# First projection of a hybrid encoder layer: one plain float32 matmul per product in place of three on split operands, and the newest convolution tap taken from the product's bank on ScalarE

## The chip, the cores and the metric

The kernel runs on one core of one Trainium2 chip. The metric is the device time of one execution in microseconds; lower is better. Engines are named as in the profile: PE is TensorE's matmul side, PEld its weight load, DVE VectorE, ACT ScalarE, POOL GpSimd, SP the queue from which this kernel issues its DMAs.

## The reference

One layer of an encoder, on 4096 prompt frames and 8 streams of 16 sample frames (one more tile of 128 rows). The change lies in the first 1536 columns of the input projection and the causal convolution of width 4 behind them:

```python
xn = rms_norm(h, ln_g)                     # D_MODEL = 1024
proj = xn @ w_in
qkv_a, a_raw, b_raw, z_a, q_b, k_b, v_b, z_b = jnp.split(proj, split_at, axis=-1)   # qkv_a: 1536 columns
xcat = jnp.concatenate([conv0, qkv_a], axis=1)
conv = sum(xcat[:, j:j + t] * conv_w[j] for j in range(CONV_W))                     # CONV_W = 4
new_conv = xcat[:, xcat.shape[1] - (CONV_W - 1):]
conv = jax.nn.silu(conv)
```

Then come l2 norms of queries and keys, a gated delta rule, band attention for the other columns, an output projection and an embedding gate. All arrays are float32.

## The kernel before

The program is a row of phases with a barrier of all engines between them: `project_a` (names `a_`), `project_b` (`b_`), the delta rule (`d_`, for the samples `e_`), attention (`f_`, `g_`) and `combine` (`h_`). Only `project_a` changes.

`project_a` walks over 16 blocks of two row tiles (256 tokens); the middle one, block 8, has a third tile, the sample rows, and so 384 columns. In a block it makes 12 groups `g` of 128 output channels. A group is one product: a PSUM bank `psG[g % 4]` [128 channels x 256 tokens], summed over KT = 8 slices of the contraction. It comes out transposed, channels on partitions. `matmul3` makes each slice of three matmuls on operands of type float32r: high weights by high activations (L88), high by low (L89), low by high (L90); high is a rounded copy and low the rest. So a product is 24 matmuls.

The operands: SP loads the weights in 32 pieces of [128 x 384] into 7 staging slots that share memory with the second `act` buffer; ACT makes the high part (`hi_part`, L458), DVE and POOL by turns the low part (`lo_part`, L265), and SP waits for those before it fills a slot again. Half of the pieces are split ahead of block 0, half between its first groups. The activations: ACT squares and scales a tile (L442, L446), PE transposes it into `psT` (L560), DVE multiplies it with the norm's gain into `x_full` (L662), ACT takes the high part (L453), DVE the low part (L668). Two of these per block, for the tiles of the next block, after groups 3 and 8 (the low parts after groups 4 and 9; the middle block's third tile after groups 10 and 11). `x_full` is also written to DRAM for `project_b` (`spill`) and feeds a small plain float32 product of 32 columns for the gates (`gate_product`, L585).

After a product ACT copies the bank to `raw` (L513), POOL puts the last 3 tokens of the block before ahead of it (L405, L408), and DVE makes the convolution: a tensor_scalar for the oldest tap (L682), then three scalar_tensor_tensor (L685); ACT follows with the SiLU (L462), one group late. PE may write bank `g % 4` again when `raw` of four groups ago was copied (`evac`). In the first groups of the next block PE also multiplies keys and queries (`keys_queries`, L600), which ACT copies out (`take_kq`, L469) to buffers that SP stores. The order on each engine is the one written out in the loops over `g`.

A block of the products starts at PE with the wait for its last tile's low part:

```python
pe.wait_ge(lo_ok, own[-1] + 1)
```

Of the kernel before, what the change touches and what calls it, by code (L numbers as in the profile page):

```python
# [25 lines left out]
F32 = mybir.dt.float32  # L26
# [5 lines left out]
P = 128  # L32
# [82 lines left out]
def project_a(nc, d, s):  # L115
# [13 lines left out]
    RING, SLOTS = 6, 7  # L129
    CUTS = [0, 3 * P, 6 * P, 9 * P, QKV]  # L130
    PIECES = [(k, CUTS[i], CUTS[i + 1]) for i in range(4) for k in range(KT)]
    WIDEST = max(b - a for k, a, b in PIECES)
    HALVES = len(PIECES) // 2
    with ExitStack() as stack:
        ph = Phase(nc, stack)
        w_hi = ph.sb("a_w_hi", [P, KT, QKV], F32R)
        w_lo = ph.sb("a_w_lo", [P, KT, QKV], F32R)
        x_raw = [ph.sb(f"a_x{i}", [P, D]) for i in range(2)]
        squares = ph.sb("a_squares", [P, D], mybir.dt.bfloat16)
        x_full = [ph.sb(f"a_x_full{i}", [P, KT, P]) for i in range(2)]  # L140
# [27 lines left out]
        w, c = na, u  # L168
        nx, rx, g_, bden = sp_, c, ln_w, w
# [14 lines left out]
        w_in = [ph.sem(f"a_w_in{i}") for i in range(SLOTS)]  # L184
        w_hi_ok = ph.sem("a_w_hi_ok")
        w_lo_v = ph.sem("a_w_lo_v")
        w_lo_g = ph.sem("a_w_lo_g")
# [7 lines left out]
        hi_ok = ph.sem("a_hi_ok")  # L195
        lo_ok = ph.sem("a_lo_ok")
# [3 lines left out]
        halo_ok = ph.sem("a_halo_ok")  # L200
        conv = ph.sem("a_conv")
# [16 lines left out]

        stage = [act[1][:, :, :].rearrange("p g n -> p (g n)")[:, i * WIDEST:(i + 1) * WIDEST] for i in range(SLOTS)]

# [35 lines left out]
        def weights_ready(eng, upto):  # L256

            eng.wait_ge(w_lo_v, (upto + 1) // 2)
            if upto > 1:
                eng.wait_ge(w_lo_g, upto // 2)  # L260

        def lo_part(eng, m, done):
            k, a, b = PIECES[m]
            eng.wait_ge(w_hi_ok, m + 1)
            eng.tensor_tensor(w_lo[:, k, a:b], stage[m % SLOTS][:, 0:b - a], w_hi[:, k, a:b].bitcast(F32),  # L265
                              ALU.subtract).then_inc(done, 1)
# [4 lines left out]
        def _(sp):  # L271
# [6 lines left out]
            def spill(t):  # L278
                sp.wait_ge(full_ok, t + 1)
                sp.dma_start(d.xT[order[t]], x_full[t % 2][:, :, :]).then_inc(spilled[t % 2], 16)  # L280
# [98 lines left out]
        def _(pool):  # L379
# [17 lines left out]
            def halos(b, g):  # L397
# [3 lines left out]
                if n >= RING:  # L401
                    pool.wait_ge(conv, TAPS * (n - RING + 1))
# [16 lines left out]
            for i in range(HALVES // 2):  # L419
                lo_part(pool, 2 * i + 1, w_lo_g)  # L420
            for b in range(BLOCKS):
                ahead = list(tiles_of(b + 1))
                for g in range(G):
                    halos(b, g)
                    if b == 0 and g < HALVES // 2:
                        lo_part(pool, HALVES + 2 * g + 1, w_lo_g)
# [10 lines left out]
        def _(e):  # L437
# [10 lines left out]
            def split_hi(t):  # L448
                b, a = place(t)
                e.wait_ge(full_ok, t + 1)  # L450
                if b >= 2:
                    e.wait_ge(grp_ok, G * (b - 1))
                e.activation(xT_hi[b % 2][:, :, a * P:(a + 1) * P], x_full[t % 2][:, :, :], ACT.Copy).then_inc(hi_ok, 1)  # L453

            def hi_part(m):
                k, a, b = PIECES[m]
                e.wait_ge(w_in[m % SLOTS], 16 * (m // SLOTS + 1))
                e.activation(w_hi[:, k, a:b], stage[m % SLOTS][:, 0:b - a], ACT.Copy).then_inc(w_hi_ok, 1)  # L458

            def conv_silu(b, g):  # L460
                e.wait_ge(conv, TAPS * (G * b + g + 1))
                e.activation(act[b % 2][:, g, :], act[b % 2][:, g, :], ACT.Silu).then_inc(silu, 1)  # L462
# [2937 lines left out]
```

## Time and profile before

| | us |
|---|---|
| median of 3 runs | 3681.2 |
| the runs | 3675.8, 3681.2, 3689.9 |
| span of the profiled execution | 3678.1 |
| PE busy in the span | 3394.7 (92%) |
| DVE busy | 2181.8 (59%) |
| ACT busy | 1388.4 (38%) |
| POOL busy | 979.1 (27%) |
| first and last product of `project_a` start | 26.3 and about 747 |

The span is counted from the first to the last instruction; 3.1 us lie between it and the median of the runs. A PE row's length runs from a matmul's start to the end that the profile models for it, and neighbours overlap; the rate of PE is read from the distance of two starts, not from that length. "x16" counts records. A wait in brackets is idle time of the engine ahead of the row, with what ended it.

### The profile page before, as it was taken

How to read it: one execution, taken by the hardware profiler on the slowest of the kernel's cores; microseconds unless marked ns; L12 is line 12 of the kernel's file. 1: busy time of each engine (PE TensorE's matmuls, PEld its weight loads, DVE VectorE, ACT ScalarE, POOL GpSimd, SP SyncE). 2: the span in 40 equal slices, each digit the busy share in tenths (PEclk: the TensorE clock that was granted, in tenths of full speed). 3: DMA queues.
4: the chain of work that ended last, by engine and by line, in shares of the span. 5: the costliest groups of instructions: out<-in, count | busy, mean ns of one | idle time of the engine just before them, and what ended most of it. 6: DMA issues, size and time to landing. Idle time of an engine off the chain costs nothing. (4 is left out here: it accounts for less than half of the span.)

```text
span 3678.1 us, 69025 instructions
## 1 busy us (share of the span) xinstructions
PE 3394.7 (92%) x26606; PEld 2899.7 (79%) x26606; DVE 2181.8 (59%) x4410; ACT 1388.4 (38%) x2650; POOL 979.1 (27%) x1281
## 2 busy tenths in 40 slices
PE   7999999969998999998787567999997999999998
PEld 6999899957877888886777455888885888888887
DVE  7777687747987968761556455666664322323332
ACT  5555455533223323211555324666663111111111
POOL 3222122228996644400666400000000000000000
PEclk9999999979999999998999788999998999999999
DMA  5433333345337453434765543222225121212121
GB/s 157 116 105 105 107 108 112 89 149 152 127 103 227 133 158 103 123 105 142 250 209 191 135 139 124 73 76 85 73 70 175 56 74 56 69 60 68 61 69 36
DMA packets 320478, 420.06 MB, mean 114 GB/s; under 512 B 189923, under 2 KB 212739, under 8 KB 315574
## 3 DMA queue, kind: packets, MB, share of 16 engines
q1 hardware_dynamic: 320190, 416.17, 36.7%
q8 instruction: 187, 3.06, 0.3%
q14 instruction: 101, 0.83, 0.1%
HBM read 259.25 MB, written 159.46 MB: 114 GB/s over the span
## 5 line engine op out<-in xcount | busy, mean ns | idle before, releaser
L88 PE MATMUL b_psP<-b_w_hi,b_xT_hi 128*128 128x512 f32 x1320 | 518.9, 393 | 38.5 <-DVE b_xT_lo L1319 21.8
L89 PE MATMUL b_psP<-b_w_lo,b_xT_hi 128*128 128x512 f32 x1320 | 516.8, 391 | 0.0
L90 PE MATMUL b_psP<-b_w_hi,b_xT_lo 128*128 128x512 f32 x1320 | 516.5, 391 | 0.0
L88 PE MATMUL a_psG<-a_xT_hi,a_w_hi 128*128 128x256 f32 (+1 forms) x1536 | 453.6, 295 | 21.0 <-DVE a_xT_lo L668 19.5
L89 PE MATMUL a_psG<-a_xT_lo,a_w_hi 128*128 128x256 f32 (+1 forms) x1536 | 441.3, 287 | 0.0
L90 PE MATMUL a_psG<-a_xT_hi,a_w_lo 128*128 128x256 f32 (+1 forms) x1536 | 440.6, 287 | 0.0
L88 PEld LDWEIGHTS a_psG<-a_xT_hi,a_w_hi 128*128 128x128 f32 x1536 | 294.9, 192 | 42.6 <-DVE a_xT_lo L668 23.5
L88 PEld LDWEIGHTS b_psP<-b_w_hi,b_xT_hi 128*128 128x128 f32 x1320 | 249.8, 189 | 97.7 <-DVE b_xT_lo L1319 45.6
L685 DVE SCALAR_TENSOR_TENSOR a_act<-a_raw,a_taps,a_act 128x256 f32<-128x256 f32 x576 | 289.1, 502 | 20.6
L89 PEld LDWEIGHTS a_psG<-a_xT_lo,a_w_hi 128*128 128x128 f32 x1536 | 295.3, 192 | 0.0
L90 PEld LDWEIGHTS a_psG<-a_xT_hi,a_w_lo 128*128 128x128 f32 x1536 | 295.3, 192 | 0.0
L90 PEld LDWEIGHTS b_psP<-b_w_hi,b_xT_lo 128*128 128x128 f32 x1320 | 249.6, 189 | 52.3
L89 PEld LDWEIGHTS b_psP<-b_w_lo,b_xT_hi 128*128 128x128 f32 x1320 | 249.8, 189 | 51.6
L2652 DVE CUSTOM_DVE_ANT_0 f_neg<-f_score,f_bias 128x640 f32<-128x640 f32 (+4 forms) x256 | 192.4, 780 | 82.4 <-PE f_score L2552 52.7
L3143 POOL TENSOR_SCALAR h_var<-h_ssq 128x1 f32<-128x1 f32 x33 | 6.3, 190 | 866.4 <-ACT h_squares L3175 866.4
L88 PE MATMUL h_psH<-h_w_hi,h_mT_hi 128*128 128x512 f32 x528 | 209.4, 397 | 5.0 <-DVE h_w_lo L107 5.0
L1036 DVE TENSOR_TENSOR b_tmp_v<-b_M,b_col_v 128x62 f32<-128x62 f32 (+28 forms) x464 | 207.0, 489 | 3.7
L2471 ACT ACTIVATE f_prob<-f_neg,f_low 128x640 f32<-128x640 f32 (+4 forms) x256 | 201.2, 788 | 17.9 <-DVE f_low L2652 17.9
L408 POOL COPY a_halo<-a_raw 128x3 f32<-128x3 f32 x192 | 74.0, 386 | 502.0 <-ACT a_raw L513 500.6
L1282 ACT ACTIVATE b_rows<-b_psP 128x512 f32<-128x512 f32 x99 | 59.3, 599 | 390.6 <-PE b_psP L90 382.8
L90 PE MATMUL h_psH<-h_w_hi,h_mT_lo 128*128 128x512 f32 x528 | 206.6, 391 | 0.0
L89 PE MATMUL h_psH<-h_w_lo,h_mT_hi 128*128 128x512 f32 x528 | 206.5, 391 | 0.0
(368 smaller groups left out, 7493.7 us busy)
## 6 DMA issues: line engine op xcount, KB each, us to landing
rows_b<-b_rows SPq DMA_DIRECT2D x165, 256.0 KB, 2.1
b_x_full<-xT SPq DMA_DIRECT2D x78, 512.0 KB, 4.3
qkvB<-a_act SPq DMA_DIRECT2D x16, 1536.0 KB, 5.4
d_conv_T<-qkvB SPq DMA_DIRECT2D x16, 1536.0 KB, 10.7
xT<-a_x_full SPq DMA_DIRECT2D x33, 512.0 KB, 3.6
h_mixed<-mixed SPq DMA_DIRECT2D x33, 512.0 KB, 4.0
out<-h_y SPq DMA_DIRECT2D x33, 512.0 KB, 2.9
a_x<-in_x_prompt SPq DMA_DIRECT2D x32, 512.0 KB, 4.4
```

Source lines behind the costliest of these rows:

```text
L88: nc.tensor.matmul(out, x_hi, w_hi, start=first, stop=False)
L89: nc.tensor.matmul(out, x_hi, w_lo, start=False, stop=False)
L90: return nc.tensor.matmul(out, x_lo, w_hi, start=False, stop=last)
L408: pool.tensor_copy(halo[:, g, :], x[:, N:]).then_inc(halo_ok, 1)
L685: v.scalar_tensor_tensor(out, x[:, j:j + N], taps[:, j, g:g + 1], out, ALU.mult, ALU.add).then_inc(conv, 1)
L1036: eng.tensor_tensor(t, U[:, c0:c1, j:j + 1].to_broadcast([P, c1 - c0, L]), factor.unsqueeze(1).to_broadcast([P, c1 - c0, L]), ALU.mult).th ...
L1282: e.activation(rows[u % ROWS][:, :], psP[u % BANKS][:, :], ACT.Copy if seg == V else ACT.Silu).then_inc(taken, 1)
L2471: e.activation(prob[h % 4][:, 0:n], neg[h % 2][:, 0:n], ACT.Exp, scale=-1.0, bias=low[a.b][:, h:h + 1], accum_out=total[a.b][:, h:h + 1]). ...
L2652: v.tensor_tensor_reduce(neg[h % 2][:, 0:n], score[h % 2][:, 0:n], bias[:, h, KEYS - n:], -1.0 / ROOT, BIG, ALU.add, ALU.min, low[a.b][:, ...
L3143: g.tensor_scalar(var[:, :], ssq[:, :], 1.0 / D, EPS, ALU.mult, ALU.add).then_inc(e_var, 1)
```

## The change

Each product is now 8 plain float32 matmuls on `w` and `xT`, which are whole float32 tiles. The split operands, the staging slots, and all instructions that made high and low parts are gone. SP loads the weights straight into `w`, one semaphore per piece, without waits. `full` writes the normalised tile straight into `xT[b % 2]`, from which the products, the gate product and the spill read; the spill's source now lies in runs of 128 elements. It waits for the block two before to be through with the buffer.

The newest tap of the convolution (index 3) is made by ACT from the bank, as a copy with a scale per channel, into `act`; DVE adds the other three taps onto it. The DVE chain has three instructions instead of four. A bank is free when ACT has read it twice (`newest`, in place of `evac`). The waits on the `act` buffer (stored, keys and queries made, squares made) move with the first write from DVE to ACT.

```diff
-        w_hi = ph.sb("a_w_hi", [P, KT, QKV], F32R)
-        w_lo = ph.sb("a_w_lo", [P, KT, QKV], F32R)
+        w = ph.sb("a_w", [P, KT, QKV])
-        xT_hi = [ph.sb(f"a_xT_hi{i}", [P, KT, room[i]], F32R) for i in range(2)]
-        xT_lo = [ph.sb(f"a_xT_lo{i}", [P, KT, room[i]], F32R) for i in range(2)]
+        xT = [ph.sb(f"a_xT{i}", [P, KT, room[i]]) for i in range(2)]
...
             for m, (k, a, b) in enumerate(PIECES):
-                if m >= SLOTS:
-                    weights_ready(sp, m - SLOTS + 1)
-                sp.dma_start(stage[m % SLOTS][:, 0:b - a], d.w_in[k * P:(k + 1) * P, a:b]).then_inc(w_in[m % SLOTS], 16)
+                sp.dma_start(w[:, k, a:b], d.w_in[k * P:(k + 1) * P, a:b]).then_inc(w_in[m], 16)
...
+            def newest_tap(b, g):
+
+                if b >= 2 and g == 0:
+                    e.wait_ge(stored[b % 2], 16 * (b // 2))
+                    e.wait_ge(kq_ps, 4 * (b - 1))
+                    e.wait_ge(qsq_ok, b - 1)
+                e.activation(act[b % 2][:, g, :], psG[g % 4][:, 0:N], ACT.Copy, scale=taps[:, HALO, g:g + 1]).then_inc(newest, 1)
...
                     e.activation(raw[n % RING][:, HALO:], psG[g % 4][:, 0:N], ACT.Copy).then_inc(evac, 1)
+                    newest_tap(b, g)
                     if g >= 1:
                         conv_silu(b, g - 1)
-                    if b == 0 and g < HALVES // 2:
-                        hi_part(HALVES + 2 * g)
-                        hi_part(HALVES + 2 * g + 1)
...
             def product(out, cols, b, n, first):
                 for k in range(KT):
                     if first is not None:
-                        weights_ready(pe, first + k + 1)
-                    last = matmul3(nc, out, w_hi[:, k, cols], w_lo[:, k, cols], xT_hi[b % 2][:, k, 0:n],
-                                   xT_lo[b % 2][:, k, 0:n], k == 0, k == KT - 1)
+                        pe.wait_ge(w_in[first + k], 16)
+                    last = nc.tensor.matmul(out, w[:, k, cols], xT[b % 2][:, k, 0:n], start=k == 0, stop=k == KT - 1)
                 return last
...
-                pe.wait_ge(lo_ok, own[-1] + 1)
+                pe.wait_ge(full_ok, own[-1] + 1)
                 for g in range(G):
                     if G * b + g >= 4:
-                        pe.wait_ge(evac, G * b + g - 3)
+                        pe.wait_ge(newest, G * b + g - 3)
...
             def full(t):
                 v.wait_ge(xT_ps, t + 1)
-                if t >= 2:
-                    v.wait_ge(spilled[t % 2], 16 * (t // 2))
-                    v.wait_ge(lo_ok, t - 1)
-                    v.wait_ge(ab_ok, t - 1)
-                v.tensor_tensor(x_full[t % 2][:, :, :], psT[:, :].rearrange("p (k n) -> p k n", k=KT),
+                b, a = place(t)
+                if b >= 2:
+                    v.wait_ge(grp_ok, G * (b - 1))
+                    for old in tiles_of(b - 2):
+                        v.wait_ge(spilled[old % 2], 16 * (old // 2 + 1))
+                    v.wait_ge(ab_ok, tiles_of(b - 2)[-1] + 1)
+                v.tensor_tensor(normalised(t), psT[:, :].rearrange("p (k n) -> p k n", k=KT),
                                 lnT[:, :].unsqueeze(2).to_broadcast([P, KT, P]), ALU.mult).then_inc(full_ok, 1)
...
             def convolve(b, g):
...
-                if b >= 2 and g == 0:
-                    v.wait_ge(stored[b % 2], 16 * (b // 2))
-                    v.wait_ge(kq_ps, 4 * (b - 1))
-                    v.wait_ge(qsq_ok, b - 1)
                 out = act[b % 2][:, g, :]
-                done = TAPS * n
-                v.tensor_scalar(out, x[:, 0:N], taps[:, 0, g:g + 1], None, ALU.mult).then_inc(conv, 1)
-                for j in range(1, TAPS):
-                    v.wait_ge(conv, done + j)
+                v.wait_ge(newest, n + 1)
+                for j in range(HALO):
+                    if j:
+                        v.wait_ge(conv, HALO * n + j)
                     v.scalar_tensor_tensor(out, x[:, j:j + N], taps[:, j, g:g + 1], out, ALU.mult, ALU.add).then_inc(conv, 1)
```

On PE, block 0: in the kernel before, the last slice of group 2 and the first of group 3 stand around the gate product of both tiles (L585).

```order
L88 MATMUL a_psG2<-a_xT_hi0,a_w_hi 128x256
L89 MATMUL a_psG2<-a_xT_lo0,a_w_hi 128x256
L90 MATMUL a_psG2<-a_xT_hi0,a_w_lo 128x256
L585 MATMUL a_psAB<-a_x_full0,a_w_ab 32x128 x8
L585 MATMUL a_psAB<-a_x_full1,a_w_ab 32x128 x8
L88 MATMUL a_psG3<-a_xT_hi0,a_w_hi 128x256
L89 MATMUL a_psG3<-a_xT_lo0,a_w_hi 128x256
L90 MATMUL a_psG3<-a_xT_hi0,a_w_lo 128x256
```

The same place in the changed kernel, with the transposes of the next block's first tile (L516) behind group 3:

```order
L523 MATMUL a_psG1<-a_xT0,a_w 128x256 x8
L523 MATMUL a_psG2<-a_xT0,a_w 128x256 x8
L540 MATMUL a_psAB<-a_xT0,a_w_ab 32x128 x16
L523 MATMUL a_psG3<-a_xT0,a_w 128x256 x8
L516 MATMUL a_psT<-a_ident,a_x0 128x128 x8
L523 MATMUL a_psG0<-a_xT0,a_w 128x256 x8
```

A slice is three matmuls of three kinds before, and a whole product is 8 of one kind now; what stands between the groups is the same.

On ACT, block 1, groups 3 to 6, before: a table load for the gates' exponential, and the high part of a tile (L453) between two copies.

```order
L513 ACTIVATE a_raw3<-a_psG3 128x256 [waits a_halo_ok,a_conv,a_grp_ok]
L462 ACTIVATE a_act1<-a_act1 128x256 [waits a_conv]
L469 ACTIVATE a_kq1<-a_psK 128x512 [waits a_kq_out1,a_kq_ps]
L495 ACT_TABLE_LOAD
...
L513 ACTIVATE a_raw4<-a_psG0 128x256 [waits a_halo_ok,a_conv,a_grp_ok]
L462 ACT_TABLE_LOAD
...
L453 ACTIVATE a_xT_hi0<-a_x_full0 128x8x128 [waits a_grp_ok,a_full_ok]
L513 ACTIVATE a_raw5<-a_psG1 128x256 [waits a_halo_ok,a_conv,a_grp_ok]
```

After (L434 is the SiLU, L477 the copy to `raw`, L430 the newest tap), groups 5 to 7 of block 1:

```order
L477 ACTIVATE a_raw5<-a_psG1 128x256 [waits a_halo_ok,a_conv,a_grp_ok]
L430 ACTIVATE a_act1<-a_psG1,a_taps 128x256
L434 ACTIVATE a_act1<-a_act1 128x256 [waits a_conv]
L418 ACTIVATE a_squares,a_ssq<-a_x1 128x1024 [waits a_ssq_ok,a_x_in1]
L477 ACTIVATE a_raw0<-a_psG2 128x256 [waits a_halo_ok,a_conv,a_grp_ok]
L430 ACTIVATE a_act1<-a_psG2,a_taps 128x256
```

The high part is gone, and each copy of a bank is followed at once by a second read of that bank, ahead of the SiLU that waits for DVE.

## Rows read from the trace of the kernel before

**Rows 1.** Busy time by engine in stretches; the first is one regular block.
```profile
core 0: us, PE busy (x) PEld busy (x) DVE busy (x) ACT busy (x) POOL busy (x), PEclk, DMA share, GB/s
115.97:159.87 43.90, 43.40 (x408) 40.90 (x408) 33.85 (x67) 23.48 (x44) 11.06 (x30) 1.00 0.38 109
...
384.30:389.30 5.00, 5.00 (x16) 5.00 (x17) 0.00 (x0) 0.00 (x0) 0.00 (x0) 0.50 0.76 315
...
2600.30:2601.50 1.20, 1.20 (x13) 1.07 (x12) 0.57 (x1) 0.60 (x1) 0.00 (x0) 1.00 0.77 191
```

**Rows 2.** Timeline of PE, start of a regular block.
```profile
203.77 0.39 PE L88 MATMUL a_psG<-a_xT_hi,a_w_hi 128*128 128x256 f32 x1 [0.51 <-DVE a_xT_lo L668]
```

**Rows 3.** Timeline of PE in a product: start us, length us, engine, line.
```profile
640.33 0.28 PE L88 MATMUL a_psG<-a_xT_hi,a_w_hi 128*128 128x256 f32 x1
...
640.93 0.28 PE L90 MATMUL a_psG<-a_xT_hi,a_w_lo 128*128 128x256 f32 x1
```

**Rows 4.** Timeline of PE in the middle block, three starts apart.
```profile
411.92 0.33 PE L88 MATMUL a_psG<-a_xT_hi,a_w_hi 128*128 128x384 f32 x1
...
412.44 0.33 PE L88 MATMUL a_psG<-a_xT_hi,a_w_hi 128*128 128x384 f32 x1
```

**Rows 5.** Groups of instructions by form, whole span: busy, mean ns | idle before.
```profile
L88 PE MATMUL a_psG<-a_xT_hi,a_w_hi 128*128 128x256 f32 x1440 | 419.6, 291 | 16.6 <-DVE a_xT_lo L668 15.0 <-DVE a_w_lo L265 1.4
...
L88 PE MATMUL a_psG<-a_xT_hi,a_w_hi 128*128 128x384 f32 x96 | 34.0, 354 | 4.5 <-DVE a_xT_lo L668 4.5
```

**Rows 6.** Timeline of PE from the last instructions of block 7 to block 8.
```profile
379.08 0.65 PE L585 MATMUL a_psAB<-a_x_full,a_w_ab 128*32 128x128 f32 x16
384.19 0.69 PE L88 MATMUL a_psG<-a_xT_hi,a_w_hi 128*128 128x384 f32 x1 [4.47 <-DVE a_xT_lo L668]
384.68 0.52 PE L89 MATMUL a_psG<-a_xT_lo,a_w_hi 128*128 128x384 f32 x1
```

**Rows 7.** Timeline of PE, attention scores, plain float32, neighbouring pairs of records.
```profile
2600.83 0.38 PE L2552 MATMUL f_score<-f_KT,f_QT 64*128 64x256 f32 x2
...
2601.05 0.38 PE L2552 MATMUL f_score<-f_KT,f_QT 64*128 64x256 f32 x2
```

**Rows 8.** Timeline of PE, plain float32 of 128 columns in the sample phase.
```profile
2111.73 1.84 PE L2073 MATMUL e_ps<-e_base,e_TT 128*128 128x128 f32 x15
2113.40 1.84 PE L2073 MATMUL e_ps<-e_TT,e_base 128*128 128x128 f32 x15
```

**Rows 9.** Timeline of PE ahead of the first product.
```profile
9.65 1.94 PE L560 MATMUL a_psT<-a_ident,a_x 128*128 128x128 f32 x8 [9.65 <-ACT a_x L446]
14.97 1.94 PE L560 MATMUL a_psT<-a_ident,a_x 128*128 128x128 f32 x8 [3.38 <-DVE a_x_full L662]
26.33 0.58 PE L88 MATMUL a_psG<-a_xT_hi,a_w_hi 128*128 128x256 f32 x1 [9.43 <-DVE a_xT_lo L668]
```

**Rows 10.** Timeline of DVE in the same stretch.
```profile
12.64 1.04 DVE L265 TENSOR_TENSOR a_w_lo<-a_act,a_w_hi 128x384 fp32r<-128x384 f32 x1 [0.27 <-ACT a_w_hi L458]
13.61 1.21 DVE L662 TENSOR_TENSOR a_x_full<-a_psT,a_lnT 128x1024 f32<-128x1024 f32 x1
```

**Rows 11.** Timeline of SP: the issue of weight pieces 6 to 12.
```profile
12.55 5.25 SPq L324 DMA_DIRECT2D a_act<-in_w_in  x7
```

**Rows 12.** Timeline of PE, block 0, third quarter of the weights.
```profile
61.24 0.39 PE L88 MATMUL a_psG<-a_xT_hi,a_w_hi 128*128 128x256 f32 x1 [1.42 <-DVE a_w_lo L265]
```

**Rows 13.** Timeline of PE, block 1, keys and queries of block 0.
```profile
87.38 1.09 PE L600 MATMUL a_psK<-a_act 64*64 64x128 f32 x16 [2.59 <-ACT a_kq L469]
```

**Rows 14.** Groups of ACT and DVE in the regular block of rows 1.
```profile
L513 ACT ACTIVATE a_raw<-a_psG 128x256 f32<-128x256 f32 x12 | 4.5, 375 | 10.7 <-PE a_psG L90 10.7
...
L682 DVE TENSOR_SCALAR a_act<-a_raw,a_taps 128x256 f32<-128x256 f32 x13 | 4.4, 337 | 7.7 <-ACT a_raw L513 7.7
...
L668 DVE TENSOR_TENSOR a_xT_lo<-a_x_full,a_xT_hi 128x1024 fp32r<-128x1024 f32 x2 | 2.4, 1222 | 0.8 <-ACT a_xT_hi L453 0.8
L453 ACT ACTIVATE a_xT_hi<-a_x_full 128x1024 fp32r<-128x1024 f32 x2 | 2.1, 1050 | 0.7 <-DVE a_x_full L662 0.7
```

More of the change, by code:

```diff
@@ L183, in project_a @@
         rated = ph.sem("a_rated")
[L184 to L187, printed above, removed]
+        w_in = [ph.sem(f"a_w_in{i}") for i in range(len(PIECES))]
         x_in = [ph.sem(f"a_x_in{i}") for i in range(2)]
@@ L200, in project_a @@
         halo_ok = ph.sem("a_halo_ok")
+        newest = ph.sem("a_newest")
         conv = ph.sem("a_conv")
@@ L217, in project_a @@
         V_AB, S_AB = 10 + PARTS, 3
-        stage = [act[1][:, :, :].rearrange("p g n -> p (g n)")[:, i * WIDEST:(i + 1) * WIDEST] for i in range(SLOTS)]
         def tiles_of(b):
@@ L279, in spill @@
                 sp.wait_ge(full_ok, t + 1)
-                sp.dma_start(d.xT[order[t]], x_full[t % 2][:, :, :]).then_inc(spilled[t % 2], 16)
+                sp.dma_start(d.xT[order[t]], normalised(t)).then_inc(spilled[t % 2], 16)
             def store_kq(b, f):
@@ L401, in halos @@
                 if n >= RING:
[L402 removed]
+                    pool.wait_ge(conv, HALO * (n - RING + 1))
                 if b:
@@ L418, in _ @@
             norm(1)
-            for i in range(HALVES // 2):
-                lo_part(pool, 2 * i + 1, w_lo_g)
             for b in range(BLOCKS):
@@ L479, in _ @@
             scale(0)
-            hi_part(0)
-            hi_part(1)
             scale(1)
-            for m in range(2, HALVES):
-                hi_part(m)
-                if m == 4:
-                    split_hi(0)
-                if m == 8:
-                    split_hi(1)
             e.wait_ge(consts, 16 * (TAPS + 2))
@@ L498, in gates @@
                     e.wait_ge(ab_v, at + 3)
-                    e.activation(ln_w[:, :], w[:, :], ACT.Ln).then_inc(ab_s, 1)
+                    e.activation(ln_w[:, :], eu[:, :], ACT.Ln).then_inc(ab_s, 1)
             for b in range(BLOCKS):
@@ L527, in _ @@
                             scale(ahead[0])
-                        if g == 4:
-                            split_hi(ahead[0])
                     if len(ahead) > 1:
@@ L534, in _ @@
                             scale(ahead[1])
-                        if g == 9:
-                            split_hi(ahead[1])
                     if len(ahead) > 2:
@@ L541, in _ @@
                             scale(ahead[2])
-                        if g == 11:
-                            split_hi(ahead[2])
                     for step in gate_steps[b, g]:
@@ L584, in gate_product @@
                     for x in range(PARTS):
-                        last = nc.tensor.matmul(psAB[PCOLS * x:PCOLS * (x + 1), at], w_ab[:, k0 + x, :], x_full[t % 2][:, k0 + x, :],
+                        last = nc.tensor.matmul(psAB[PCOLS * x:PCOLS * (x + 1), at], w_ab[:, k0 + x, :], normalised(t)[:, k0 + x, :],
                                                 start=k0 == 0, stop=k0 + PARTS == KT)
@@ L726, in gates @@
                     v.reciprocal(beta[:, :], bden[:, :]).then_inc(ab_v, 1)
-            for i in range(HALVES // 2):
-                lo_part(v, 2 * i, w_lo_v)
-                if i == 2:
-                    full(0)
-                if i == 3:
-                    split_lo(0)
-                if i == 4:
-                    full(1)
-                if i == 5:
-                    split_lo(1)
+            full(0)
+            full(1)
             v.wait_ge(consts, 16 * (TAPS + 2))
@@ L741, in _ @@
                 ahead = list(tiles_of(b + 1))
-                if b == 1:
-                    v.wait_ge(w_lo_g, HALVES)
                 for g in range(G):
                     convolve(b, g)
-                    if b == 0 and g < HALVES // 2:
-                        lo_part(v, HALVES + 2 * g, w_lo_v)
                     if g == 3 and ahead:
                         full(ahead[0])
-                    if g == 4 and ahead:
-                        split_lo(ahead[0])
                     if g == 8 and len(ahead) > 1:
                         full(ahead[1])
-                    if g == 9 and len(ahead) > 1:
-                        split_lo(ahead[1])
                     if g == 10 and len(ahead) > 2:
                         full(ahead[2])
-                    if g == 11 and len(ahead) > 2:
-                        split_lo(ahead[2])
                     for step in gate_steps[b, g]:
```

48 lines of the change are left out of this document (10 added, 38 removed).

## Prediction, made before the changed kernel was run

> **What bounds the kernel now.** I read first the busy time by engine in one regular block of the first projection [rows 1]. The reader is to see that PE is busy for 43.40 of 43.90 us at the full granted clock, DVE for 33.85 and ACT for 23.48. The missing 0.5 us is one wait at the block's start, for the low part of its last tile [rows 2]. So PE sets the pace, and whatever the change takes from ACT, DVE and POOL is cover that nobody waits for, but for a few waits priced below. The question is how long PE takes for a product.
>
> That is read from the distance of starts in PE's timeline, since the lengths of neighbours overlap. Before, six matmuls of 256 columns stand 0.60 us from first to last, five steps, 0.120 us each [rows 3]. A product has 24 of them: 2.88 us. In the middle block three steps of 384 columns take 0.52 us, 0.173 each, 4.16 us a product [rows 4]. There are 180 products of the first kind and 12 of the second (the counts 1440 and 96 of slices over 8 [rows 5]).
>
> **The product after.** The profile writes a plain float32 matmul as two records: the gate product of one tile is 8 matmuls in the program and 16 records in the trace [rows 6]. How far apart two such records lie is seen at the attention scores: plain float32, 256 columns. Their records come in pairs, one for each half of the partitions, side by side; one pair starts at 2600.83, the next at 2601.05 [rows 7], at the full granted clock [rows 1]. With two digits that is 0.22; I take 0.216, a hair over twice 256 columns at 2.4 GHz (0.213), as the 128-column records with full 128x128 weights also stand a little over twice 128 columns apart: 15 records from 2111.73 to 2113.40, 0.111 each [rows 8]. Those rows also show that a weight load of 128 columns per record hides in 0.111 us, so it hides in 0.216. The upper bound for a record of 256 columns is twice 0.111, 0.223; the lower is 0.213.
>
> A product is then 8 x 2 x 0.216 = 3.46 us against 2.88: **+0.58 us, 180 times, +104 us** (bounds +96 and +124). With 384 columns 16 x 0.324 = 5.18 against 4.16: +1.02, 12 times, +12 us. Both lie on PE and so on the path: **+116 us**.
>
> **What is taken away.** The start. Before, the first product begins at 26.33, released by the low part of the second tile [rows 9]. After, its operand is the tile as DVE writes it. The first transposes end at 9.65 + 1.94 = 11.6; DVE's multiplication started only at 13.61, behind a weight's low part that ended at 13.7 [rows 9, 10] and now is gone. So: 11.7 + 1.2 = 12.9; the second transposes 13.0 to 15.0 (they began at 14.97 on the same release [rows 9]); the second multiplication to 16.3; first product at 16.4, **-9.9 us**. Weights must be there: pieces 6 and 7 are issued from 12.55 on, after the taps, as before [rows 11], and are wanted some 2 us after the first product begins at the earliest. If they came 2 us late, the term would be -8.
>
> In block 0 PE waits 1.42 us for a low part of the weights [rows 12]; loads now run ahead without waits: -1.4. At the starts of 11 blocks stands the wait of about 0.51 us for the last tile's low part [rows 2]; the first of the 11 is at 115.97, the last at 709.44. After, PE waits for the multiplication itself, which DVE does after group 8, three products earlier: -5.6. Before the middle block the wait is 4.47 us [rows 6], because its third tile is multiplied after group 10 and split after group 11 with DVE running behind. Now the multiplication ends while PE is still in group 11: -4.5. That wait was followed by half the granted clock: 16 matmuls in 5.00 us [rows 1], where 16 x 0.173 = 2.8 would do; with the wait gone I expect the clock to hold: -2.2. In block 1 PE waits 2.59 us for ACT's copy of keys and queries, itself held by a store [rows 13]; products that are 0.58 us longer let the store catch up by two of them: -1.2, and 1.4 remain.
>
> Sum of the gains: 9.9 + 1.4 + 5.6 + 4.5 + 2.2 + 1.2 = **24.8 us**.
>
> **What moves at no cost, and its cover.** The newest tap is one more ACT instruction per product; its nearest row is the copy of the same bank, 375 ns [rows 14]. ACT gains 12 x 0.375 = 4.5 us a block and loses two high parts, 2.1 [rows 14]: about 26 of 51 us. Behind the tap ACT queues the SiLU of the group before, and the chain of DVE waits for the tap; but that chain loses 337 ns [rows 14], so its end comes at the same time within 0.1 us. PE waits for the tap too: a bank is free some 0.3 us later, but the bank is wanted again after three other products, 10.4 us. DVE falls to 33.85 - 12 x 0.337 - 2 x 1.22 = 27.4 us a block. The waits that went to ACT at a block's group 0 are for the store and the readers of the block two before, a block ago by then. The spill in short runs has a block and more before anyone waits for it; SP's issues number the same and stand in the same order. Should one of these covers fail, it costs PE that wait in each block. The later phases have the same instructions.
>
> **Sum.** 116 - 24.8 = +91.1 us. The profiled span of 3678.1 becomes 3769.2; with the 3.1 us around it, 3772.3, set against the median 3681.2 of runs that spread from 3675.8 to 3689.9.
>
> **The rivals.** (1) *A record costs its columns once.* If the second pass over the columns were free, the step would stay at 0.120 as for one split matmul: 16 x 0.120 = 1.92 us, -0.96 x 180 = -173; with 384 columns 16 x 0.173 = 2.77, -1.39 x 12 = -17; with the gains 3681.2 - 190 - 25 = **3466**. PE would need 31.9 us a block and still be over DVE's 27.4. For it speaks only that PE's port reads the same bytes; against it the step of the scores, nearly twice 0.120, and 0.111 for only 128 columns [rows 7, 8]. The Trainium skill (Perfetto Trace Analysis, Engine Utilization, first footnote) halves the output rate for FP32_LOW_HIGH; if that held for the whole matmul, an estimate from it is 8 x 2 x 0.107 = 1.71 us a product and some 3430 us in all. The trace does not agree, since each of a matmul's two records already takes twice its columns. The same skill (FP8 and Floating Point Precision, TensorE Precision Notes) gives true FP32 four passes; by that alone a product would be 8 x 4 x 0.107 = 3.41 us, an estimate.
>
> (2) *The bank returns too late.* ACT reads it twice, in order, behind waits for DVE and table loads. This decides when newest comes more than 10.4 us after its product, that is when ACT stands three groups behind. At 1.5 us in each of 15 blocks: +22, **3795**. Against it: ACT waits for PE 10.7 us in the regular block [rows 14].
>
> (3) *A record of full weights is slower than I read.* With the bound 0.223 for all: 3.57 us a product, +124 and, in the middle, 16 x 0.334 = 5.34, +14: 3681.2 + 138 - 25 = **3794**. For it: the scores use half the rows each. Against: twice 0.111 counts the fixed part of a record twice.
>
> (4) *The clock.* Should a wait at the start of a block go over into half clock as at the middle block [rows 6], each costs some 3 us; one or two lie within the range. That the change does not do what it says I rule out: the compiled order has 8 plain matmuls a product.
>
> **How the numbers follow.** Forecast 0.88, rival (1) 0.03, rival (2) 0.04, rival (3) 0.04, no net change because the gains are larger than any row shows 0.01. The likeliest time is 3772. The range: downward 5 us for the spread of runs, 8 for a record at 0.213, 4 for more given back in blocks 0 and 1; upward 8 for the runs, 6 for waits that stay, and most of the way to rivals (2) and (3): 3755 to 3794. A measurement of this kernel tells about 0.5% (18 us) from no change; the forecast is 2.5% above. Slower by more: 0.96; within: 0.01; faster by more: 0.03.
>
> **What would show it.** In the profile after: L523 of 256 columns with 2880 records, starts 0.216 apart; a regular block of 43.9 + 12 x 0.58 - 0.5 = 50.3 us, PE busy throughout; first product near 16.4; no wait before the middle block and no half clock there; DVE near 27 us and ACT near 26 a block; last product some 91 us later than before. Wrong would be a step under 0.2 (rival 1), PE idle with ACT's newest tap named as what ended it (rival 2), or a step of 0.223 (rival 3).

## The result, and the profile after

The changed kernel takes 3767.1 us (median of 3 runs, 3765.2 to 3769.8) against 3681.2. The ratio is 1.023, with a 95% interval from 1.0205 to 1.0258. The forecast was 3772, with a range from 3755 to 3794. The profiled execution has a span of 3763.4 us, 85.3 more than before.

The busy time of the regular block of the first projection answers to [rows 1]:

```profile
core 0: us, PE busy (x) PEld busy (x) DVE busy (x) ACT busy (x) POOL busy (x), PEclk, DMA share, GB/s
114.33:164.66 50.33, 50.33 (x316) 41.86 (x312) 27.60 (x52) 25.87 (x55) 7.42 (x29) 1.00 0.34 95
```

The block has grown from 43.90 to 50.33 us. PE is busy all of it, while DVE has fallen from 33.85 to 27.60 and POOL from 11.06 to 7.42. ACT has risen from 23.48 to 25.87. So the kernel gave work away mostly on engines that nobody waited for, and took on work at the one that sets the pace.

How long a product takes is read from the starts on PE's timeline, as in [rows 3, 4]. The first two rows are 10 records of 256 columns apart, the last two 10 records of 384 columns:

```profile
119.76 0.59 PE L523 MATMUL a_psG<-a_xT,a_w 128*128 128x256 f32 x2
...
121.92 0.81 PE L523 MATMUL a_psG<-a_xT,a_w 128*128 128x256 f32 x3
...
424.62 1.13 PE L523 MATMUL a_psG<-a_xT,a_w 128*128 128x384 f32 x3
...
427.85 1.13 PE L523 MATMUL a_psG<-a_xT,a_w 128*128 128x384 f32 x3
```

2.16 us over 10 is 0.216 a record, and 3.23 over 10 is 0.323. A matmul is two records, so a product takes 16 x 0.216 = 3.46 us, where 24 x 0.120 = 2.88 stood before. The middle block's takes 5.17 us in place of 4.16.

Groups of instructions in the same block (line, engine, operation, count | busy, mean ns | idle before):

```profile
L523 PE MATMUL a_psG<-a_xT,a_w 128*128 128x256 f32 x192 | 43.4, 382 | 0.0
...
L632 DVE SCALAR_TENSOR_TENSOR a_act<-a_raw,a_taps,a_act 128x256 f32<-128x256 f32 x36 | 18.8, 522 | 22.4 <-POOL a_raw L385 16.9 <-ACT a_act L430 4.6
L430 ACT ACTIVATE a_act<-a_psG,a_taps 128x256 f32<-128x256 f32 x13 | 6.1, 467 | 0.0
...
L477 ACT ACTIVATE a_raw<-a_psG 128x256 f32<-128x256 f32 x12 | 4.6, 382 | 22.7 <-PE a_psG L523 22.7
```

PE has no idle time ahead of its products. ACT idles 22.7 us ahead of its copies because PE has not finished the next bank: the arrow points from the engine that waits to the one that is late. The newest tap (L430) costs 467 ns, the plain copy of the same bank (L477) 382.

All waits of PE in the stage, in total, with their number and the longest (the stage is `project_a`; PE's last instruction of it ends at 852 us):

```profile
engine line waited for: us in total, times, longest us
PE a_psT L516 <- ACT a_x L422: 8.7, 1, 8.7
PE a_psK L555 <- ACT a_kq L441: 6.4, 3, 3.2
PE a_psT L516 <- DVE a_xT L619: 1.5, 1, 1.5
PE a_psG L523 <- DVE a_xT L619: 1.3, 1, 1.3
PE a_psAB L540 <- ACT a_ssq_rows L447: 0.8, 1, 0.8
```

The products wait once, 1.3 us ahead of the first of all. The waits at the blocks' starts [rows 2], the one before the middle block [rows 6], the one for the weights' low part [rows 12] and the one in block 1 [rows 13] are gone; the three waits for `kq` that are left stand behind the last product.

Two places on PE's timeline show it. First the start, which answers to [rows 9], then the step into the middle block, which answers to [rows 6]:

```profile
8.73 1.94 PE L516 MATMUL a_psT<-a_ident,a_x 128*128 128x128 f32 x8 [8.73 <-ACT a_x L422]
12.18 1.94 PE L516 MATMUL a_psT<-a_ident,a_x 128*128 128x128 f32 x8 [1.51 <-DVE a_xT L619]
15.44 8.94 PE L523 MATMUL a_psG<-a_xT,a_w 128*128 128x256 f32 x28 [1.32 <-DVE a_xT L619]
...
416.60 0.64 PE L540 MATMUL a_psAB<-a_xT,a_w_ab 128*32 128x128 f32 x16
417.17 1.24 PE L523 MATMUL a_psG<-a_xT,a_w 128*128 128x384 f32 x3
```

The first product begins at 15.44 in place of 26.33. At 417.17 no wait stands before the 384-column product, where 4.47 us stood, and the granted clock stays at 1.00.

The bill on PE is closed at the first instruction behind the last product, on the timeline of the kernel before and of the changed kernel:

```profile
749.73 1.09 PE L600 MATMUL a_psK<-a_act 64*64 64x128 f32 x16
```

```profile
838.46 1.09 PE L555 MATMUL a_psK<-a_act 64*64 64x128 f32 x16
```

The products end 88.7 us later. The sum from rows: the longer products 0.576 x 180 + 1.01 x 12 = +115.8. Start -10.9. Block 0's wait -1.4. The boundaries -5.6. The middle block's wait -4.5 and its half clock about -2.8. Block 1's wait -2.6, and a small wait for `ssq_rows` in the middle block, which grew from 0.4 to 0.8, +0.4. Together +88.4. (At its start each kernel runs at half rate for some 5 us, as the last section shows; that stands on both sides and cancels.)

### The profile page after: what moved, and what is told of

Read it like the earlier page. It is cut to its first block and busy times, and to the rows that moved or that the text cites. A ratio compares the mean times of both kernels' runs of the same rounds, so it can differ in the third digit from the quotient of the medians.

```text
span 3763.4 us, 65739 instructions
## 1 busy us (share of the span) xinstructions
PE 3509.1 (93%) x25070; PEld 2900.3 (77%) x25070; DVE 2065.3 (55%) x4169; ACT 1412.7 (38%) x2777; POOL 906.6 (24%) x1265
## 5 line engine op out<-in xcount | busy, mean ns | idle before, releaser
L523 PE MATMUL a_psG<-a_xT,a_w 128*128 128x256 f32 (+1 forms) x3072 | 715.7, 390 | 1.3 <-DVE a_xT L619 1.3
L523 PEld LDWEIGHTS a_psG<-a_xT,a_w 128*128 128x128 f32 x3072 | 575.6, 190 | 114.8 <-issue 12.7
L632 DVE SCALAR_TENSOR_TENSOR a_act<-a_raw,a_taps,a_act 128x256 f32<-128x256 f32 x576 | 301.1, 523 | 372.8 <-POOL a_raw L385 274.7
L90 PE MATMUL h_psG<-h_w_hi,h_hT_lo 128*128 128x512 f32 x528 | 205.5, 389 | 0.0
L88 PE MATMUL h_psG<-h_w_hi,h_hT_hi 128*128 128x512 f32 x528 | 205.4, 389 | 0.0
L89 PE MATMUL h_psG<-h_w_lo,h_hT_hi 128*128 128x512 f32 x528 | 205.4, 389 | 0.0
L971 DVE TENSOR_TENSOR b_M<-b_M,b_tmp_v 128x62 f32<-128x62 f32 (+28 forms) x464 | 203.9, 475 | 1.1
L477 ACT ACTIVATE a_raw<-a_psG 128x256 f32<-128x256 f32 x192 | 73.4, 382 | 338.7 <-PE a_psG L523 338.7
```

Of the source, the lines that this page charges most:

```text
L88: nc.tensor.matmul(out, x_hi, w_hi, start=first, stop=False)
L89: nc.tensor.matmul(out, x_hi, w_lo, start=False, stop=False)
L90: return nc.tensor.matmul(out, x_lo, w_hi, start=False, stop=last)
L477: e.activation(raw[n % RING][:, HALO:], psG[g % 4][:, 0:N], ACT.Copy).then_inc(evac, 1)
L523: last = nc.tensor.matmul(out, w[:, k, cols], xT[b % 2][:, k, 0:n], start=k == 0, stop=k == KT - 1)
L632: v.scalar_tensor_tensor(out, x[:, j:j + N], taps[:, j, g:g + 1], out, ALU.mult, ALU.add).then_inc(conv, 1)
```

## Experiments

Each kernel's time stands beside runs of the kernel before on the same chip. Ratios are to those, with 95% intervals. Two executions of one kernel differ in the later phases, which nothing here touches: the changed kernel's first stage ended (with ACT's last copy of it) at 852.5 and 851.9 us in two profiled executions, yet their spans are 3763.4 and 3754.6. So small effects are read from the end of the first stage and not from the span. A figure from one trace still has 1 to 3 us of play: the first product of the changed kernel stands between 15.4 and 16.5 us in the six traces that have its start, and the stretches at half clock differ too, as told below.

### The changed kernel again

Nothing is edited.

> The changed kernel once more, as the reference for the other three of this call. My theory: 3767 us as before, within the spread of 5 us.

Measured: 3766.2 us (3756.3 to 3770.6), ratio 1.0228 [1.0211, 1.0245]. The loss repeats.

### The newest tap back on DVE

The changed kernel, with all four taps on DVE and the bank free after one copy. Of the change only the plain operands, with their loading and making, are left.

```diff
                     e.activation(raw[n % RING][:, HALO:], psG[g % 4][:, 0:N], ACT.Copy).then_inc(evac, 1)
-                    newest_tap(b, g)
...
-                        pe.wait_ge(newest, G * b + g - 3)
+                        pe.wait_ge(evac, G * b + g - 3)
...
-                v.wait_ge(newest, n + 1)
...
+                v.tensor_scalar(out, x[:, HALO:HALO + N], taps[:, HALO, g:g + 1], None, ALU.mult).then_inc(conv, 1)
```

> The changed kernel with plain products, but all four taps on DVE again and the bank free after ACT's one copy. My theory (PE alone sets the pace, the tap's place costs and gains nothing): the time of the changed kernel within 3 us, about 3767; the regular block stays 50.3 us with PE busy throughout, DVE rises from 27.6 to about 31.7 us a block, ACT falls from 25.9 to about 20.2. Rival (the second read of the bank delays PE): some 20 us faster than the changed kernel, 3745. Rival (the longer DVE chain holds something): slower by 5 us or more.

Measured: 3769.5 us (3766.8 to 3771.4), ratio 1.0235 [1.0218, 1.0252], the changed kernel's within the interval. The same stretch of the trace:

```profile
114.33:164.66 50.33, 50.33 (x324) 41.86 (x312) 32.05 (x64) 21.70 (x44) 8.67 (x29) 1.00 0.35 95
```

DVE is busy 32.05 us in place of 27.60, ACT 21.70 in place of 25.87, and the block lasts 50.33 in both. Moving the tap is worth nothing while PE sets the pace at 50 us. The loss is not the tap's; it comes with the operands, and the starts on PE's timeline say how: the products are longer.

### Halves of 128 columns

The changed kernel, with each product in two halves of 128 columns (three pieces in the middle block): twice the matmuls and more, the same columns in all.

```diff
-                for k in range(KT):
...
-                    last = nc.tensor.matmul(out, w[:, k, cols], xT[b % 2][:, k, 0:n], start=k == 0, stop=k == KT - 1)
+                for a in range(0, n, P):
+                    for k in range(KT):
...
+                        last = nc.tensor.matmul(out[:, a:a + P], w[:, k, cols], xT[b % 2][:, k, a:a + P],
+                                                start=k == 0, stop=k == KT - 1)
```

> The changed kernel with each product of 256 columns made as two of 128 (three in the middle block): the same columns, twice the matmuls and weight loads. My theory (a record costs twice its columns and a small fixed part, 0.111 us at 128 columns with full weights, and the weight load stays hidden): 32 records of 0.1116 against 16 of 0.216, +0.115 us a product, +21 us, with the middle block +23, about 3790. Rival (fixed part as with narrow weights, 0.109): +7 us. Rival (weight loads come into the open when they are twice as many): +100 us or more.

Measured: 3792.8 us (3788.6 to 3797.0), ratio 1.030 [1.0283, 1.0317]; that is 26.5 above the changed kernel's repeat in the same experiments. The stage ends at 876.7 in place of 851.9, +24.8, where the records make some 23 and the later start of this execution 0.7. Two rows of its timeline are 25 records apart:

```profile
118.24 0.61 PE L524 MATMUL a_psG<-a_xT,a_w 128*128 128x128 f32 x4
...
121.03 0.50 PE L524 MATMUL a_psG<-a_xT,a_w 128*128 128x128 f32 x3
```

2.79 over 25 is 0.1116 us, as in [rows 8]. The time of a plain float32 product is its columns, twice per record. What a record costs beyond them is 0.1116 - 2 x 128/2400 = 0.005 us here and 0.216 - 0.213 = 0.003 at 256 columns. A weight load for every 128 columns still hides. That is the check on the price that carried the forecast: had each instruction been dear rather than each column, doubling the instructions would have cost far more than 25 us.

### Half of the slices

The changed kernel, with slices 4 to 7 of each contraction left out, so a product is 8 records and half the sum is missing.

```diff
-                    last = nc.tensor.matmul(out, w[:, k, cols], xT[b % 2][:, k, 0:n], start=k == 0, stop=k == KT - 1)
+                    if k < KT // 2:
+                        last = nc.tensor.matmul(out, w[:, k, cols], xT[b % 2][:, k, 0:n], start=k == 0, stop=k == KT // 2 - 1)
```

> The changed kernel with each large product made of 4 of the 8 slices of the contraction; the other half of the sum is left out. My theory (each plain matmul costs two records of 0.216 us on the path): a product falls from 3.46 to 1.73 us, 180 x 1.73 + 12 x 2.58 = 342 us less, 3425 us; the regular block is 50.3 - 12 x 1.73 = 29.6 us, just over the 27.6 us of DVE, so waits of up to 1 us a block may come on top, 3440 at most. Rival (another engine is as late as PE): above 3500.

Measured: 3536.1 us (3524.7 to 3557.0), ratio 0.9605 [0.9562, 0.9648]. The expectation missed by over 100 us: the stage ends 220 us earlier (the products 226), not the 342 of the records left out. PE's waits in the stage and one block of it:

```profile
PE a_psK L556 <- ACT a_kq L441: 49.0, 23, 8.2
PE a_psAB L541 <- ACT a_ssq_rows L447: 29.4, 14, 3.5
PE a_psT L516 <- ACT a_x L422: 12.6, 3, 9.8
PE a_psAB L541 <- DVE a_xT L620: 5.1, 10, 1.5
```

```profile
150.00:184.70 34.70, 31.52 (x217) 24.91 (x217) 27.38 (x53) 25.20 (x55) 8.71 (x30) 0.95 0.49 138
```

No engine is busy throughout: PE 31.5, DVE 27.4 and ACT 25.2 of 34.7 us. PE waits 49 us in all for ACT's copy of keys and queries (ACT in turn for the stores of `kq`), and 29 us for one small copy, `ssq_rows`, ahead of a gate product. That copy stands in ACT's queue behind table loads and other work. The waits come from the order and latency of a chain, not from an engine that is full, and the clock falls to 0.95 behind them. This block is the shortest of the run; the other regular ones take 35.9 to 37.6 us. The two parts of the shortfall can be read from the trace. Between the first product and the last PE waits 78 us, against 0.8 in the changed kernel, and it works 75 us of the stretch at a granted clock of 0.50, of which up to half, 38 us, is lost: up to 115 us, where the products fell 116 us short. So rival (1) would hardly have reached its 3466 either: it took PE's 31.9 us a block as the next pace, and in this run, where PE has less work than that, the blocks take 34.7 to 37.6. How the waits would divide between the chain of `kq` and `ssq_rows` if one were removed wasn't tried.

### Two banks in place of four

The changed kernel, with `psG[g % 2]`. PE may write a bank when its newest tap of two groups ago is made, which leaves ACT one product (3.46 us) and not three (10.4).

```diff
-                    if G * b + g >= 4:
-                        pe.wait_ge(newest, G * b + g - 3)
...
+                    if G * b + g >= 2:
+                        pe.wait_ge(newest, G * b + g - 1)
```

> The changed kernel with two banks for the products in place of four, so that PE wants a bank again after one other product. My theory (ACT frees a bank within 1.0 us of the product's end, at worst 2.5 us before the next but one begins in the trace with four banks): no wait comes up, 3767 within 4 us. Rival (the bank's return with two reads is tight): PE idle on the newest tap after table loads, +20 us or more.

Measured: 3765.4 us (3758.9 to 3770.1), ratio 1.0218 [1.02, 1.0236]; the stage ends at 851.6. PE is busy for 50.33 of 50.33 us in the regular block here too. No wait of PE for the newest tap comes up. The bank's return has slack even with a third of the room, and rival (2) is dismissed.

### The split operands kept, the tap moved

The kernel before with the one other part of the change: the newest tap on ACT, three taps on DVE.

```diff
                     e.activation(raw[n % RING][:, HALO:], psG[g % 4][:, 0:N], ACT.Copy).then_inc(evac, 1)
+                    newest_tap(b, g)
...
-                        pe.wait_ge(evac, G * b + g - 3)
+                        pe.wait_ge(newest, G * b + g - 3)
```

> The kernel before with its split products, and only the newest tap moved to ACT: the other half of the change alone. My theory: PE stays the bound at 24 x 0.120 us a product; DVE falls from 33.9 to about 29.8 us a block, so the tile's low part at a block's start is ready earlier and the eleven waits of 0.51 us shrink or go, as does part of the 4.47 us before the middle block: 4 to 12 us faster than before, about 3673. Rival (the waits hang on ACT's high part and not on DVE's pace): no change, 3681. Rival (ACT's second read delays banks): slower, 3700.

Measured: 3669.7 us (3665.4 to 3673.7), ratio 0.9963 [0.995, 0.9977], a small gain over the kernel before. Here the same move that was worth nothing above is worth about 10 us: the products end at 740.31 in place of 749.73. DVE has 337 ns less a group, so the low part of the last tile is done when PE wants it. The waits at the boundaries (5.6 us) and in block 0 (1.4) are gone, and the middle block's is shorter (PE's timeline):

```profile
379.88 0.45 PE L88 MATMUL a_psG<-a_xT_hi,a_w_hi 128*128 128x384 f32 x1 [3.10 <-DVE a_xT_lo L681]
```

3.10 us in place of 4.47, and after it the granted clock stays at 1.00, which is worth another 2.8:

```profile
379.88:385.00 5.12, 5.12 (x38) 4.87 (x40) 0.00 (x0) 0.64 (x3) 0.00 (x0) 1.00 0.74 309
```

Those terms alone come to more than 9.4 us. Block 1 took 2.1 back: it lasts 48.6 us in place of 46.5, since behind a wait of 2.13 us for `kq` at 84.8 the granted clock is 0.50 for 6.8 us, where the kernel before waits 2.59 and stays at 1.00. Nothing in this run says why the clock fell in one and not in the other.

### Whose lateness the middle block's wait is: two trials

First, in the kernel before, the third tile's high part (on ACT) and low part (on DVE) moved ahead of group 11's taps.

```diff
-                        if g == 11:
+                        if g == 10:
                             split_hi(ahead[2])
...
                 for g in range(G):
+                    if g == 11 and len(ahead) > 2:
+                        split_lo(ahead[2])
                     convolve(b, g)
...
-                    if g == 11 and len(ahead) > 2:
-                        split_lo(ahead[2])
```

> The kernel before with one move: the sample tile ahead of the middle block gets its high part right after group 10 and its low part ahead of group 11's taps. My theory (the wait of 4.47 us is the low part standing behind group 11's taps, and the half clock after it is its consequence): the low part comes some 2 to 3 us earlier, the wait falls under 2.5 us, the clock stays full, together 4 to 7 us faster, about 3676. Rival (the clock falls there whatever the wait): only the 2 to 3 us of the wait.

Measured: 3681.9 us (3675.2 to 3688.4), ratio 1.0 [0.9991, 1.001]; the 4 to 7 us that were expected did not come. PE's wait, and DVE's timeline ahead of it:

```profile
384.60 0.44 PE L88 MATMUL a_psG<-a_xT_hi,a_w_hi 128*128 128x384 f32 x1 [3.88 <-DVE a_xT_lo L668]
```

```profile
374.63 1.74 DVE L726 RECIPROCAL a_beta<-a_na 16x256 f32<-16x256 f32 x1
...
379.54 1.52 DVE L685 SCALAR_TENSOR_TENSOR a_act<-a_raw,a_taps,a_act 128x256 f32<-128x256 f32 x3
380.98 1.22 DVE L662 TENSOR_TENSOR a_x_full<-a_psT,a_lnT 128x1024 f32<-128x1024 f32 x1
383.32 1.23 DVE L668 TENSOR_TENSOR a_xT_lo<-a_x_full,a_xT_hi 128x1024 fp32r<-128x1024 f32 x1 [1.12 <-ACT a_xT_hi L453]
```

The wait fell only from 4.47 to 3.88 us, though 1.8 us of taps no longer stand ahead of the low part: it now waits 1.12 us for ACT's high part. The multiplication itself starts at 380.98, after PE is out of work, because DVE is without a gap from 373.75 to 382: it works off the gates' reciprocal and two groups of taps first. Then multiplication, high part and low part follow one another, 3.6 us. The half clock behind the wait is shorter as well, 3.4 us in place of 6.8. But behind the wait for `kq` in block 1, 2.56 us at 86.8, this execution has 3.4 us of half clock that the kernel before has not, and the products end at 749.13, only 0.6 us earlier.

So, second, the tile was taken a group earlier on PE and DVE, on top of the kernel with the moved tap: PE transposes it after group 9, DVE multiplies it before the taps of group 10. On ACT the high part moved with them (not shown), but the scaling of the tile stayed where it was, after group 9.

```diff
-                    if g == 10 and len(ahead) > 2:
+                    if g == 9 and len(ahead) > 2:
                         transposes(ahead[2])
...
-                    if g == 10 and len(ahead) > 2:
-                        full(ahead[2])
-                    if g == 11 and len(ahead) > 2:
-                        split_lo(ahead[2])
+                    if g == 9 and len(ahead) > 2:
+                        full(ahead[2])
+                        split_lo(ahead[2])
```

> The kernel before with the newest tap on ScalarE (as in the run that kept the split operands), and the middle block's third tile handled one group earlier on every engine: PE transposes it after group 9 instead of 10, DVE multiplies it and takes its low part in a row after group 9 (before the taps of group 10), ACT takes its high part after group 9. If the wait before the middle block is DVE's backlog (the multiplication starts only when DVE has worked off its queue, 3 us after the transposes could be done), the low part ends near 378 in that trace's clock, PE's group 11 ends near 379, and the wait of 3.10 us goes whole: products end 3 us earlier than in that run, near 737, span near 3661. If it is not the backlog but the transposes or ACT's scaling that come late, DVE's multiplication will stand with an idle gap named PE a_psT before it, and 2 us or more of the wait stay. In both cases the time lies within 4 us of 3669.

Measured: 3672.1 us (3668.3 to 3679.9), ratio 0.9972 [0.9963, 0.9982], not told apart from the kernel with the moved tap alone. PE's timeline, then ACT's:

```profile
371.05 1.97 PE L573 MATMUL a_psT<-a_ident,a_x 128*128 128x128 f32 x8 [3.12 <-ACT a_x L447]
```

```profile
367.96 0.38 ACT L525 ACTIVATE a_raw<-a_psG 128x256 f32<-128x256 f32 x1 [1.41 <-PE a_psG L90]
...
369.85 1.14 ACT L447 ACTIVATE a_x<-a_x,a_rstd 128x1024 f32<-128x1024 f32 x1
```

Both theories were half right. The low part is done at 377.8 in place of 379.8, and the wait for it is gone. That DVE's backlog was the whole of it isn't shown: in the kernel with the tap alone PE was out of work at 376.8, and here it comes later. For a wait of 3.12 us stands in the old one's place one group earlier: ACT scales the tile only behind four other instructions (group 9's copy at 367.96, its newest tap, a SiLU, the second tile's high part), and PE wants to transpose it right behind group 9. This time the granted clock fell, for 6.8 of these 6.9 us:

```profile
369.60:376.50 6.90, 5.45 (x36) 4.71 (x37) 5.33 (x6) 2.44 (x3) 2.02 (x2) 0.52 0.48 166
```

The products end at 742.06, 1.75 us later than without the move. A move of ACT's scaling a group earlier as well wasn't tried.

### Do the gains need the change?

The kernel before with the tap moved, the third tile's parts ahead of group 11's taps, and the start put in another order: DVE multiplies and splits the first tiles ahead of most of the weights' low parts, and ACT makes their high parts earlier to match (not shown).

```diff
                 lo_part(v, 2 * i, w_lo_v)
-                if i == 2:
-                    full(0)
-                if i == 3:
-                    split_lo(0)
-                if i == 4:
-                    full(1)
-                if i == 5:
-                    split_lo(1)
+                if i == 0:
+                    full(0)
+                if i == 1:
+                    split_lo(0)
+                    full(1)
+                if i == 2:
+                    split_lo(1)
```

> The kernel before with split products, and the gains of the change without its price: the tap on ACT, the move of the sample tile, and at the start both activation tiles taken through DVE and ACT ahead of most weight pieces. My theory: first product at about 19 us in place of 26.3 (-7), the waits at blocks' starts and before the middle block gone (-5.6, -6.7), -1 elsewhere: about 3661. Rival (weight pieces come later for it and PE waits in block 0 instead): 3668 to 3675.

Measured: 3669.1 us (3667.5 to 3673.4), ratio 0.9964 [0.9951, 0.9978], 8 us above the theory and in the range of the rival. The stage ends 14.3 us earlier than before, more than with the tap alone (9.8). Against that kernel the first product begins 8.1 us sooner, but block 1 only 2.8: most of what the earlier start gave is lost again in block 0:

```profile
18.42 0.58 PE L88 MATMUL a_psG<-a_xT_hi,a_w_hi 128*128 128x256 f32 x1 [3.80 <-DVE a_xT_lo L679]
...
35.86 1.28 PE L571 MATMUL a_psT<-a_ident,a_x 128*128 128x128 f32 x8 [2.47 <-ACT a_x L447]
```

Against the kernel before the first product begins 7.9 us sooner. ACT meanwhile waits 7.2 us for the weights' arrival in three waits, and the scaling of the next tile stands in its queue behind them. PE gets it late, and half clock follows, from 36.6 to 40.0. So some 10 to 14 us of the changed kernel's gains can be had without its price, and not all 27. In time this version and the one with the tap alone are equal, and both beat the kernel before by about 0.4%.

## Why the prediction was right

**The product.** 0.216 and 0.324 us a record were read from other phases; measured are 0.216 and 0.323. That this carried over rested on two readings: that the scores' pairs on half the rows stand for full ones [rows 7], and that a weight load hides in 0.111 us [rows 8]. The starts of the changed kernel confirm the first, the halves of 128 columns the second. Rival (1) fell with the first look at the timeline. Rival (3), 0.223 a record, is what the halves measure per 256 columns (2 x 0.1116), and does not hold for whole records. A record is 256 columns twice, a matmul two records: 0.432 us for four times 0.107. The Trainium skill (FP8 and Floating Point Precision, TensorE Precision Notes) says four passes for true FP32, and the trace agrees within 1.5%.

**The start** gave 10.9, a little more than 9.9: the row of the first product stands at 15.44, not 16.4. The first transposes began at 8.73 in this execution, 0.9 before [rows 9], and everything behind them is earlier by that. The steps were those of the sum. The 1.0 us beyond it is chance: in the other runs with this start the first product stands at 15.4, 15.7, 16.0, 16.4 and 16.5.

**The waits.** Block 0, the 11 boundaries and the middle block went as priced. The half clock at the start of the middle block cost 2.8, priced at 2.2: it lasted to 389.8, past the 16 matmuls counted, and half of the 5.6 us from 384.19 on is lost. The forecast named the start of a block as the place where a wait could turn into half clock (rival 4). No wait was left there, so it was not put to the test; other runs on split operands show it in block 1 as well.

**Block 1's wait was mis-sized.** The forecast left 1.4 of 2.59 us; nothing is left (PE's timeline, keys and queries of block 0):

```profile
77.00 1.09 PE L555 MATMUL a_psK<-a_act 64*64 64x128 f32 x16
78.02 3.72 PE L523 MATMUL a_psG<-a_xT,a_w 128*128 128x256 f32 x16
81.67 1.09 PE L555 MATMUL a_psK<-a_act 64*64 64x128 f32 x16
```

The second set follows the products at once. The term counted only the longer products. With the tap alone 2.13 us are left, and with the tap back on DVE there is none either, so what closed the rest came with the plain operands; which part of that did it wasn't tested.

**The newest tap** was priced at 375 ns by the copy's row. Its row says 467 to 468. ACT's total was forecast near 26 all the same and is 25.87, because neighbours overlap on ACT: what a tap adds is (25.87 - 23.48 + 2.1) / 12 = 0.37 us. Either price would have cost nothing, since ACT has half of the block free.

**The cover held.** No row of PE names `newest`. The run with two banks shows that the cover was not near its end, the run with the tap on DVE that nothing is gained by doing without it.

**The total.** Forecast for the last product's end +91.1, measured +88.7. The differences above, 1.0 for the start, 0.6 for the half clock and 1.4 for block 1, less 0.4 for the small wait, make 2.6 us, where 2.4 are missing, which closes it to rounding. The span then loses 3 us in phases that are the same, of the size by which executions differ there.

## What to carry to other kernels

Price a change of operand type by the distance of starts in a trace, in columns and records per product: three split matmuls of 0.120 us (0.36) beat one plain float32 matmul of 0.432. What the splitting costs on other engines is free as long as the engine with the product is busy throughout, so look first at which engine has no idle time. The same small move, here one tap from DVE to ACT, is worth nothing in one kernel and 10 us in the other: it counts where a wait of the bound engine ends on the relieved one.

When a wait is removed by doing its producer earlier, follow the chain to the next engine: a wait of 3.10 us came back as one of 3.12 because one more instruction in ACT's queue was not moved with it.

## What the hardware showed beyond the forecast

- The split matmul has a fixed part that the plain one hardly has: 0.120 - 256/2400 = 0.013 us at 256 columns and 0.173 - 384/2400 = 0.013 at 384, against 0.003 for each record of the plain matmul.
- A Copy with a scale per channel from PSUM has a row of 467 ns, without one 382 (256 columns); neighbouring instructions of ACT overlap, so neither is what it adds to ACT's busy time.
- Half clock around a pause of PE is not a fixed price. Waits of 4.47, 3.88, 2.88, 2.47 and 3.12 us came with 6.8, 3.4, 3.4, 3.4 and 6.8 us at 0.50; the wait of 3.10 in the kernel with the moved tap with none. The same wait for `kq` in block 1 came with none in the kernel before (2.59 us) and in the one with the early start (2.12), with 3.4 us in two others (2.56 and 2.14) and with 6.8 in the kernel with the moved tap (2.13). Nothing in these runs tells why, so a difference of 2 us between single traces of two kernels proves little here.
- At the start the rate is half, though the profile shows the granted clock at 1.00. In the kernel before, PE's timeline has 20 starts between these two rows, and the stretch between them reads:

```profile
26.93 0.41 PE L90 MATMUL a_psG<-a_xT_hi,a_w_lo 128*128 128x256 f32 x1
...
31.19 0.39 PE L89 MATMUL a_psG<-a_xT_lo,a_w_hi 128*128 128x256 f32 x1
```

```profile
28.00:30.00 2.00, 2.00 (x11) 2.00 (x11) 0.83 (x1) 0.00 (x0) 0.88 (x2) 1.00 0.99 382
```

4.26 us over 20 is 0.213 us, 256 columns at the 1.2 GHz level, and from 31.5 on the step is 0.120. The changed kernel does the same over its first 5.3 us, to 20.7, and in its repeat over 3.6, to 19.3; block 0 is 0.9 us shorter there. So a stretch's rate is to be checked by its starts even where the clock column reads 1.00.
